# A two-block transformer kernel: three passes of eight products per projection unit

### What is the reference?

```python
def first_block(x, mem, ...):
    h = x
    h = h + hybrid_mixer(rmsnorm(h, norm_mix), w_in, ...)        # SSD + gated linear attention, merged, then w_o
    h = h + mem_cross_attention(rmsnorm(h, norm_xattn), rmsnorm(mem, norm_mem), w_xq, w_xkv, w_xo)
    h = h + swiglu(rmsnorm(h, norm_ffn), w_ffn_in, w_ffn_out)
    return rmsnorm(h, norm_final)

def second_block(x, meta_tokens, ...):
    h = concatenate([meta, x])
    for i in range(2):
        hn = rms_norm(h, norm_mix[i])
        h = h + (stick_breaking_mixer, rglru_mixer)[i](hn, ...)
        h = h + sq_relu_mlp(rms_norm(h, norm_mlp[i]), mlp_w_up[i], mlp_w_down[i])
    return rms_norm(h, norm_final)[:, 16:]
```

### What does the change do?

All units that run through `unit` and `lru_unit`, and the first four blocks of the first four units of `lo`, take their products in three passes over the blocks instead of block by block. A unit now waits for its high weights at its start and for its low weights ahead of the third pass. Where the operand is fresh, the first pass waits at each block for the high part, the second for the low part. The token-major units (`token_pair`), the deep down projections (`ffn_down`, `deep4`), the first parts of `so` and the last four blocks of the first four units of `lo` stay as they were.

```diff
@@ -453,21 +453,32 @@
                 nc.tensor.matmul(dst, whi[:, slot, n, :], rl, start=False, stop=False)
                 return nc.tensor.matmul(dst, wlo[:, slot, n, :], rh, start=False, stop=last)
 
+            def three_passes(dst, slot, blocks, high, low, lo_count, last, ready=None):
+
+                for k in blocks:
+                    if ready is not None:
+                        pe.wait_ge(ready[0], ready[2] + k + 1)
+                    nc.tensor.matmul(dst, whi[:, slot, k, :], high(k), start=k == 0, stop=False)
+                for k in blocks:
+                    if ready is not None:
+                        pe.wait_ge(ready[1], ready[2] + k + 1)
+                    nc.tensor.matmul(dst, whi[:, slot, k, :], low(k), start=False, stop=False)
+                pe.wait_ge(lo_ready, lo_count)
+                for k in blocks:
+                    ins = nc.tensor.matmul(dst, wlo[:, slot, k, :], high(k), start=False, stop=last and k == KB - 1)
+                return ins
+
             def unit(phase, m, j, ah, al, T, turn=None, ready=None):
 
                 u0, e0 = UNITS[phase][0], OUTS[phase]
-                pe.wait_ge(lo_ready, m + (u0 + 1))
+                pe.wait_ge(hi_ready, m + (u0 + 1))
                 if turn is None:
                     if (e0 + m) // 4:
                         pe.wait_ge(evacuated[j], (e0 + m) // 4)
                 else:
                     pe.wait_ge(evacuated[j], turn + e0 // 4)
-                for k in range(KB):
-                    if ready is not None:
-                        pe.wait_ge(ready[0], ready[1] + k + 1)
-                    last = products(acc[:, j, 0:T], (u0 + j) % 4, k, ah[:, k, 0:T], al[:, k, 0:T],
-                                    k == 0, k == KB - 1)
-                last.then_inc(unit_done, 1)
+                three_passes(acc[:, j, 0:T], (u0 + j) % 4, range(KB), lambda k: ah[:, k, 0:T], lambda k: al[:, k, 0:T],
+                             m + (u0 + 1), True, ready).then_inc(unit_done, 1)
 
             def project(phase, ah, al, T, ready=None, statistics=None):
 
@@ -539,7 +550,7 @@
                 last.then_inc(spread_done, 1)
 
             def operand(norm):
-                return xl_ready, KB * OPER[norm]
+                return xh_ready, xl_ready, KB * OPER[norm]
 
             tiles1 = [(0, P), (P, P)]
 
@@ -659,7 +670,7 @@
             pe.wait_ge(consts, 2)
             for n in range(14):
                 nc.tensor.matmul(mix[:, 2, 0:P], mean1024[:, :], mean1024[:, :], start=True, stop=True)
-            unit("xbc", 0, 0, xh, xl, T1, ready=(xl_ready, 0))
+            unit("xbc", 0, 0, xh, xl, T1, ready=(xh_ready, xl_ready, 0))
             pe.wait_ge(hi_ready, 2)
             for k in range(KB):
                 nc.tensor.matmul(acc[:, 1, 0:T1], whi[:, 1, k, :], xh[:, k, 0:T1], start=k == 0, stop=False)
@@ -726,16 +737,16 @@
                         last.then_inc(misc_ready, 1)
                     m += 1
 
-            project("ups", yh, yl, T1, (yl_ready, 0))
-            project("upg", xh, xl, T1, (yl_ready, 8))
-            project("wo", yh, yl, T1, (yl_ready, 16))
+            project("ups", yh, yl, T1, (yh_ready, yl_ready, 0))
+            project("upg", xh, xl, T1, (yh_ready, yl_ready, 8))
+            project("wo", yh, yl, T1, (yh_ready, yl_ready, 16))
 
 
             def mem_stats():
                 pe.wait_ge(msum_ready, KB - 1)
                 mean_squares("st_mem", [memsq[:, KB - 1, :]], T1, tiles1)
 
-            project("xk", memh, meml, T1, (meml_ready, 0), statistics=mem_stats)
+            project("xk", memh, meml, T1, (memh_ready, meml_ready, 0), statistics=mem_stats)
             project("xq", xh, xl, T1, operand("xattn"), statistics=lambda: stream_stats("xattn", T1))
 
             def scores(h):
@@ -782,7 +793,7 @@
                 if p:
                     values_out(p - 1)
             values_out(3)
-            project("xo", yh, yl, T1, (yl_ready, 24))
+            project("xo", yh, yl, T1, (yh_ready, yl_ready, 24))
 
 
             def ffn_down(m):
@@ -1023,14 +1034,10 @@
 
             def lru_unit(u, n, at, ready=None):
 
-                pe.wait_ge(lo_ready, u + 1)
+                pe.wait_ge(hi_ready, u + 1)
                 pe.wait_ge(evacuated[n % 4], n // 4)
-                for k in range(KB):
-                    if ready is not None:
-                        pe.wait_ge(ready[0], ready[1] + k + 1)
-                    last = products(acc[:, n % 4, 0:T2 - at], u % 4, k, xh[:, k, at:T2], xl[:, k, at:T2],
-                                    k == 0, k == KB - 1)
-                last.then_inc(unit_done, 1)
+                three_passes(acc[:, n % 4, 0:T2 - at], u % 4, range(KB), lambda k: xh[:, k, at:T2],
+                             lambda k: xl[:, k, at:T2], u + 1, True, ready).then_inc(unit_done, 1)
 
             def rec_unit(m, ready=None):
                 lru_unit(UNITS["rec"][0] + m, REC_OUT[m], 0, ready)
@@ -1065,11 +1072,10 @@
 
             u0, e0 = UNITS["lo"][0], OUTS["lo"]
             for m in range(4):
-                pe.wait_ge(lo_ready, u0 + m + 1)
+                pe.wait_ge(hi_ready, u0 + m + 1)
                 pe.wait_ge(evacuated[m], e0 // 4)
-                for k in range(4):
-                    pe.wait_ge(yl_ready, 40 + k + 1)
-                    products(acc[:, m, 0:T1], (u0 + m) % 4, k, yh[:, k, 0:T1], yl[:, k, 0:T1], k == 0, False)
+                three_passes(acc[:, m, 0:T1], (u0 + m) % 4, range(4), lambda k: yh[:, k, 0:T1], lambda k: yl[:, k, 0:T1],
+                             u0 + m + 1, False, (yh_ready, yl_ready, 40))
             for blocks in ((4,), (5,), (6, 7)):
                 for m in range(4):
                     for k in blocks:
```

### Where does the old version spend its time?

One profiled execution on the slowest core, in us unless ns is written; L12 is line 12 of the kernel. 1 busy time (PEld: TensorE's weight loads), 2 busy tenths in 40 slices (PEclk: granted clock), 3 DMA queues, 4 the chain that ended last, 5 costly groups with the idle time before them and its releaser, 6 DMA issues.

```text
span 1191.9 us, 25284 instructions
## 1 busy us (share of the span) xinstructions
PE 1175.9 (99%) x9596; PEld 1154.0 (97%) x9596; DVE 839.9 (70%) x1257; ACT 678.2 (57%) x1029; POOL 38.6 (3%) x60
## 2 busy tenths in 40 slices
PE   9999999999999999999999999999999999999997
PEld 8999989999999999999999989999999999999997
DVE  7987767987855877776676748665545898766453
ACT  6645546646534666655566637666444777665441
POOL 2002311100000000000000000000000000000000
PEclk9999999999999999999999999999999999999999
DMA  6555433576553566566544326555655545665561
GB/s 223 177 178 159 126 122 116 175 227 189 164 152 132 159 197 192 179 190 182 190 132 136 107 73 211 177 176 177 195 179 174 152 147 164 209 179 189 181 188 58
DMA packets 56776, 197.52 MB, mean 166 GB/s; under 512 B 7153, under 2 KB 9457, under 8 KB 56577
## 3 DMA queue, kind: packets, MB, share of 16 engines
q1 hardware_dynamic: 54480, 193.68, 52.4%
q10 hardware_dynamic: 2224, 2.84, 0.8%
HBM read 195.45 MB, written 1.05 MB: 165 GB/s over the span
## 4 chain that ended last, share of the span: by engine, by line
PE 89%; DVE 6%; ACT 3%; issue 1%; DMA 0%; POOL 0%; DVEq 0%; SPq 0%; ACTq 0%; POOLq 0%
PE acc L452 26%; PE acc L454 26%; PE acc L453 26%; DVE wlo L1600 2%; PE acc L497 1%; PE acc L498 1%; PE acc L499 1%; ACT whi L1097 1%; DVE xc L1728 1%; PE mix L767 1%; PE mix L748 1%; PE mix L836 1%; PE mix L638 1%; PE mix L872 1%; DMA hT<-xT 0%
## 5 line engine op out<-in xcount | busy, mean ns | idle before, releaser
L1600 DVE TENSOR_TENSOR wlo<-raw,whi 128x1024 fp32r<-128x1024 f32 x366 | 447.0, 1224 | 186.3 <-ACT whi L1097 186.3
L1097 ACT ACTIVATE whi<-raw 128x1024 fp32r<-128x1024 f32 x366 | 384.8, 1056 | 337.7 <-PE acc L454 301.4
L452 PE MATMUL acc<-xh,whi 128*128 128x256 f32 (+1 forms) x1720 | 492.1, 286 | 1.9 <-DVE xl L1607 1.9
L454 PE MATMUL acc<-xh,wlo 128*128 128x256 f32 (+1 forms) x1720 | 487.7, 284 | 0.0
L453 PE MATMUL acc<-xl,whi 128*128 128x256 f32 (+1 forms) x1720 | 487.3, 283 | 0.0
L452 PEld LDWEIGHTS acc<-xh,whi 128*128 128x128 f32 x1720 | 324.6, 189 | 6.5 <-issue 3.1
L454 PEld LDWEIGHTS acc<-xh,wlo 128*128 128x128 f32 x1720 | 324.9, 189 | 0.0
L453 PEld LDWEIGHTS acc<-xl,whi 128*128 128x128 f32 x1720 | 323.4, 188 | 0.3
L453 PE MATMUL acc<-hl,whi 128*128 128x256 f32 (+1 forms) x688 | 195.5, 284 | 0.0
L452 PE MATMUL acc<-hh,whi 128*128 128x256 f32 (+1 forms) x688 | 195.0, 283 | 0.0
L454 PE MATMUL acc<-hh,wlo 128*128 128x256 f32 (+1 forms) x688 | 194.7, 283 | 0.0
(11 more groups left out here) (381 smaller groups left out, 1299.4 us busy)
## 6 DMA issues: line engine op xcount, KB each, us to landing
raw<-w SPq DMA_DIRECT2D x366, 512.0 KB, 3.6
hT<-xT SPq DMA_DIRECT2D x2, 512.0 KB, 6.2
mem<-memT ACTq DMA_DIRECT2D x1, 1024.0 KB, 5.7
rgw<-w ACTq DMA_DIRECT2D x2, 512.0 KB, 4.1
out<-hT SPq DMA_DIRECT2D x4, 128.0 KB, 2.4
out<-hT ACTq DMA_DIRECT2D x4, 128.0 KB, 2.7
xdt<-wsmall SPq DMA_DIRECT2D x1, 192.0 KB, 6.9
pr<-par ACTq DMA_DIRECT2D x1, 114.0 KB, 4.3
```

What stands on the lines that cost most here:

```text
L452: nc.tensor.matmul(dst, whi[:, slot, n, :], rh, start=first, stop=False)
L454: return nc.tensor.matmul(dst, wlo[:, slot, n, :], rh, start=False, stop=last)
L1097: act.activation(whi[:, j, :, :].rearrange("p k c -> p (k c)"), raw[:, j, :], ACT.Copy)\
L1600: dve.tensor_tensor(wlo[:, j, :, :].rearrange("p k c -> p (k c)"), raw[:, j, :], whi[:, j, :, :].rearrange("p k c -> p (k c)").bitcast(F32 ...
```

### How long did it take before?

| | before |
|---|---|
| time, median of 3 runs | 1194.24 us (1193.99 to 1194.26) |
| the profiled execution's time | 1193.71 us |
| its span | 1191.9 us |
| mean granted TensorE clock | 0.996 |
| TensorE matmul busy | 1175.9 us, 99% of the span, 9596 instructions |
| TensorE weight load busy | 1154.0 us, 97% |
| VectorE busy | 839.9 us, 70% |
| ScalarE busy | 678.2 us, 57% |

### What did the forecast say?

TensorE, busy 99% of the span, was taken to bound the kernel. Losses of about 5.5 us at late operands, less 1 us given back, were netted as about 4.3 us slower: 1198.5 us, between 1195.0 and 1202.0 us.

### What happened to the run time?

The kernel needs nearly the same time, 0.46% more.

The changed kernel takes 1199.69 us (median of 6 runs, 1197.51 to 1200.18) against 1194.07 us for the kernel before, measured again beside it (6 runs, 1192.56 to 1194.26). The ratio is 1.0046, with a 95% interval of 1.0037 to 1.0056: slower by 5.6 us. The profiled execution took 1199.53 us with a span of 1197.6 us, 5.7 us more than the span before, so the two traces show the whole difference.

A forecast was written before the change was run, and what follows sets the result against it.

The forecast's parts named there:

- Steady state unmoved: Everywhere operands are ready: the same number of products about 0.117 us apart, so the steady state should not move.
- Its rival: Some 6,200 products: eight different weights load faster than equal pairs, 1% off spacing saves 7 us; chance of faster 0.07.
- The start: First unit: 17 products after block 7's high part at 10.34 us end at 12.35, not 11.41 us; 0.94 us lost.
- The feed-forward and nine further starts: 0.4 to 0.5 us lost at feed-forward norm; 0.4 to 0.65 us each at mixer, attention, memory, cross-attention, second-block starts.
- 1 us given back by units that waited for low weights: Units may start on high weights: TensorE's 0.6 us idle, plus the part hidden under running matmuls, gives back 1 us.

### Why was the prediction right?

The prediction was 1198.5 us, between 1195.0 and 1202.0; 1199.69 us were measured, against 1194.07 us before. The main cause of the measured outcome is the one that it named: in the first unit behind a freshly made operand TensorE waits for the high part of the last block, because only seven products stand ahead of it instead of 21, and 17 are left behind it. With these units put back to block by block the kernel took 1190.29 us, 9.4 us less than the changed one; with passes in these units alone it took 1200.81 us. (In both, one unit in four of the same projections changed its order too, although its operand was ready.) Of some 8.6 us between the traces of the changed kernel and the one put back, 6.5 us lie in the first units of nine projections, 1.4 us ahead of 81 us, and 0.8 us in the loops of the three large up projections.

The mechanism was right. That the number came within 1.2 us is in part luck: in the traces the losses are 8.9 us and the gains 3.1 us, where the prediction had 5.5 and 1 us. Its sum was loose as well. Its terms, 0.94, 0.4 to 0.5 and nine times 0.4 to 0.65 us, add up to 4.9 to 7.3 us, and 5.5 less 1 is 4.5 us, not the 4.3 us that it went on with.

- **Steady state unmoved.** The prediction said that the same number of products at the same spacing costs the same. In the feed-forward's 44 units, from the statistics behind the first to the first product of the down projection, the time is 122.54 us before and 122.54 us after, and in the second up projection 88.47 us in both. Elsewhere it moved a little, which the prediction had not counted: the second block's first up projection, whose products have 272 columns, takes 94.28 us before and 93.46 us after over the same stretch, 0.9% less, and the mixer's projections between 81 and 273 us take 0.7 us less. Its rival, that different weights in a row load faster than equal pairs, does not hold in the feed-forward, and falls far short of the 7 us that it would need.
- **The start.** 0.94 us were said to be lost in the first unit. With this unit alone put back the time fell by 1.1 to 1.4 us, so the term was right and a little small. That TensorE's clock would be at half there was not foreseen; the changed kernel is 2.89 us late at 14 us and 1.61 us at 81 us, because the kernel before has its half clock in between.
- **The feed-forward and nine further starts, 0.4 to 0.65 us each.** The mechanism held, the size varied more. The first unit took longer than in the kernel before by 1.0 us at the mixer's output projection, 0.7 at memory, 0.7 at cross attention, 0.2 at cross attention's output projection, 0.5 at the feed-forward, 0.4 at the second block's first projections, 1.3 at its first up projection, 0.7 at the recurrent layer and 1.8 at the second up projection: 7.3 us together, where some 4.6 us were put down. One more start that the prediction counted lost nothing that the trace shows. The feed-forward, from which the estimate was taken, is one of the smaller ones; at the up projections the high part of the last block is ready 2.0 and 2.6 us behind the unit's start, there 1.2 us. At cross attention the wait is not the one that was named: the high parts are ready, and 1.1 us go to the low part of the last block, with nine products still behind it.
- **1 us given back by units that waited for low weights.** The waits went, as predicted: TensorE's gaps there were 0.4 and 0.5 us. But at the up projections the gain did not stay: TensorE came there earlier and waited longer for the operand (3.1 us in five waits for ScalarE's high parts, against 1.9 us in four where the low weights still held it up).
- **What counts is the place of the last block, not the passes.** With three passes over blocks 0 to 5 and then three over blocks 6 and 7 in the same units, the kernel took 1191.11 us: 18 products stand ahead of block 6, and the first up projection's first unit lasts 3.11 instead of 4.33 us.

One part is open. Put back to block by block in the units with the wait, the kernel is not only as fast as before but 3.6 us faster, where at most 2 us were expected. Of its lead of 2.9 us in the traces, 0.4 us is one wait for low weights that is gone; the other (0.5 us) went too, but TensorE then lost 0.7 us at the start behind it. 0.6 us arise in the first up projection with its 272 columns, 0.6 us within the feed-forward (121.95 instead of 122.54 us over the stretch above) and 0.4 us within the second up projection. In these last two, one unit in four has another order than the other three. With one order throughout, block by block or passes, the feed-forward's stretch takes 122.54 to 122.55 us; with passes in one unit of four 122.36 us, with block by block in one of four 121.95 us, and with two groups in one of four 121.88 us. So this part of the lead comes with the mixture of orders that the experiment brought in, and not from units that start earlier; why a mixture runs up to 0.5% quicker is not shown.

### What carries over to other kernels?

When an operand arrives block by block, the order of products decides how long TensorE can work before it needs the last block, and how much is left once it is there: put all products of the early blocks ahead of the first product of the late ones, and let few stand behind. Regrouping by part (high, low) did no harm where everything was ready (3.6 us faster here, of which waits for low weights that went explain no more than 0.9 us), and was costly where the operand was fresh (7.0 us). A gain ahead of such a start is worth nothing if the operand, not TensorE, sets when the start can go on. And before you read an experiment by its name, count in the trace which units it changed.

### What did the runs show of the hardware that was not expected?

TensorE's clock fell to half once in every profiled execution, apart from its last microseconds, but not at the same place. Windows of the kernel before (stretch in us, its length, busy us of PE, PEld, DVE, ACT and POOL with instructions, granted clock, DMA share, GB/s):

```profile
11.00:14.00 3.00, 3.00 (x27) 3.00 (x26) 2.39 (x3) 3.00 (x10) 0.00 (x0) 1.00 0.89 306
...
75.00:78.00 3.00, 3.00 (x18) 3.00 (x18) 2.97 (x8) 1.37 (x2) 0.00 (x0) 0.61 0.60 175
```

and of the kernel after:

```profile
11.00:14.00 3.00, 3.00 (x16) 3.00 (x16) 2.55 (x4) 3.00 (x9) 0.00 (x0) 0.50 0.75 295
...
75.00:78.00 3.00, 1.11 (x9) 1.11 (x10) 2.97 (x6) 1.36 (x2) 0.00 (x0) 1.00 0.44 168
```

Before, the clock is 1.00 (2.4 GHz) at the start and 0.50 (1.2 GHz) for some 3.4 us behind the wait of 2.1 us that ends at 74 us (the stretch from 75 to 78 us shows 0.61, since the full clock is back at 77.3 us). After, it is 0.50 from about 11 to 14 us, behind an idle stretch of 2.0 us and eight products 0.40 us apart, and the wait of 2.4 us that ends at 77 us is not followed by a fall. In the start, 16 products at half clock take 3.39 us (10.92 to 14.31 us) instead of the 1.88 us that the spacing of 0.117 us gives: 1.5 us lost there; of the changed kernel's lag of 2.89 us at 14 us, 1.28 us are gone again at 81 us. Of the four other kernels that were run, the two whose first unit goes in passes fell at the start, and the two whose first unit goes block by block at 74 to 78 us. So the half clock changed its place with the first unit's order and cost about the same in either; nearly half of the lag seen at 14 us in a trace of this kernel is not yet a loss at its end. The order of the kernels does not hang on it: among runs with the same mean granted clock of 0.998 the kernel before took 1192.6 to 1193.2 us, the changed one 1197.5 us (one run), and the one with its waiting units block by block 1189.5 us.

Products that all had their operands kept one of several spacings, and no order owned one of them. A unit of 24 products with 256 columns took 2.800, 2.820 or 2.840 us, and the units of a projection mostly stayed at one of these. In the kernel before, block by block, it was 2.800 us in the memory projection and 2.840 us in the feed-forward. All in passes, cross attention's output projection took 2.820 us a unit in the changed kernel and 2.840 us in the one that differs from it in its very first unit alone. In the kernel with its waiting units block by block, the feed-forward's passes take 2.840 us up to the first such unit and 2.815 to 2.820 us behind it. With 272 columns, the first up projection's units take 3.027 us block by block and 3.000 us in passes, but its down projection takes 3.007 us for 24 products, block by block. What sets the spacing is not shown.
